# The out projection of a hybrid block as three products of split parts

## What was changed

The two out panels join the list of panels that are split, with four parts each of 2 x 128 rows and 512 columns. From the first of their parts on, room 2 isn't used. The merged rows are split too: ScalarE writes the high part to two thirds of the room of `yT`, and VectorE writes the low part over `mergedT` in place. TensorE makes 96 `fp32r` products of 512 columns a layer where it made 32 plain ones. `product`, `split_ready`, `prepared` and `lows` are the helpers of the other split panels.

```diff
--- before.py
+++ after.py
@@ -88,8 +88,8 @@
     "low_part": "w_lo",
     "mix_split": "mix_hi",
     "mix_low": "mix_lo",
-    "mix_rows_split": "rows_hi",
-    "mix_rows_low": "rows_lo",
+    "mix_rows_split": "rows_hi merged_hi",
+    "mix_rows_low": "rows_lo merged_lo",
     "split_multiplied": "half",
 }
 GROUP_OF.update({name: group for group, names in STEP_GROUPS.items() for name in names.split()})
@@ -342,6 +342,10 @@
     conv_a = room(0)
     with ExitStack() as inner:
         y_low = inner.enter_context(nc.sbuf_tensor("yT_low", [P, KD, SEQ], F32R))
+    with ExitStack() as inner:
+        y_split = inner.enter_context(nc.sbuf_tensor("yT_split", [P, 3, 4, SEQ], F32R))
+    merged_high = y_split[:, 1:3, :, :].rearrange("p n k t -> p (n k) t")
+    merged_low = top["hT_low"]
     yT = sb("yT", [P, 3, 4, SEQ])
     BRANCHES = (0, 1, 3, 2)
     BRANCH_ROOM = (0, 1, 2, 0)
@@ -398,7 +402,8 @@
 
     SPLIT_PANELS = ["a_c{}", "a_b{}", "i_q{}", "d_q{}", "g_f{}", "g_q{}", "g_i{}", "g_g{}", "m_q{}"]
     SPLIT_PANELS += [f"gate{{}}.{n}.{half}" for n in range(4) for half in range(2)]
-    BY_TOKEN = ("g_i{}", "g_g{}")
+    SPLIT_PANELS += ["out{}.0", "out{}.1"]
+    BY_TOKEN = ("g_i{}", "g_g{}", "out{}.0", "out{}.1")
     PARTS_IN_ALL = 4 * len(SPLIT_PANELS)
     first_part = {name: 4 * i for i, name in enumerate(SPLIT_PANELS)}
     FIRST_LATE = first_part["gate{}.1.1"] + 3
@@ -408,8 +413,10 @@
             rooms_ = ("a", "b", 10, 4, 5)
         elif i < FIRST_LATE:
             rooms_ = ("a", "b", 10)
+        elif i < first_part["out{}.0"]:
+            rooms_ = ("a", "b", 10, 2, 8, 9)
         else:
-            rooms_ = ("a", "b", 10, 2, 8, 9)
+            rooms_ = ("a", "b", 10, 8, 9)
         r = min(rooms_, key=lambda z: (last_user.get(z, -1), rooms_.index(z)))
         part_room.append(mix_high[:, "ab".index(r), :] if r in ("a", "b") else work_high[:, r, :])
         part_user.append((last_user.get(r, -1), r))
@@ -800,17 +807,21 @@
                     if (n, q) != (2, 0):
                         modulation_summed(pe, banks, MIX_MODULATIONS[l] + 4 * (n - 2) + q - 1)
             for half in range(2):
-                w, used = panel(f"out{l}.{half}")
                 for t in range(MT):
                     label = f"out_ready/{l}.{half}.{t}"
                     b = take(label)
-                    for k in range(KD):
-                        if k % 2 == 0:
-                            pe.wait_ge(*reached(f"merged/{l}.3.{k // 2}"))
-                        if (half, t, k) == (1, 1, KD - 1):
-                            norm_turned(f"ffn{l}", 0)
-                        ins = mm(b, top["mergedT"][:, k, t * P:(t + 1) * P], w[:, k, :], k, KD)
-                    ins.then_inc(*pe.mark(label, [used] if t else []))
+                    for h in range(4):
+                        i = first_part[f"out{{}}.{half}"] + h
+                        wh, wl, used = split_ready(l, i)
+                        pe.wait_ge(*reached(f"merged_lo/{l}.{h}"))
+                        for k in range(2):
+                            if (half, t, h, k) == (1, 1, 3, 1):
+                                norm_turned(f"ffn{l}", 0)
+                            ins = product(b, (merged_high[:, 2 * h + k, TOKENS[t]], merged_low[:, 2 * h + k, TOKENS[t]]),
+                                          (wh[:, k, :], wl[:, k, :]), (h, k) == (0, 0), (h, k) == (3, 1))
+                        if t and h < 3:
+                            ins.then_inc(*pe.mark(f"half/{l}.{i}"))
+                    ins.then_inc(*pe.mark(label, [f"half/{l}.{i}", used] if t else []))
             modulation_summed(pe, banks, MIX_MODULATIONS[l] + 7)
             ffn_tensor(l, f"ffn{l}")
 
@@ -1022,6 +1033,11 @@
                     a.wait_ge(*reached(f"ks_ready/{l}.1"))
             copy(high, whole, f"mix_hi/{l}.{i}")
 
+        def merged_split(l, q):
+
+            a.wait_ge(*reached(f"merged/{l}.3.{q}"))
+            copy(merged_high[:, 2 * q:2 * q + 2, :], top["mergedT"][:, 2 * q:2 * q + 2, :], f"merged_hi/{l}.{q}")
+
         highs_done = [0, 0]
 
         def prepared(l, form, h):
@@ -1197,6 +1213,11 @@
                 for q in range(4):
                     if (n, q) != (2, 0):
                         sigmoid_of(l, n, q)
+                    if n == 3 and q >= 2:
+                        merged_split(l, q - 2)
+            merged_split(l, 2)
+            merged_split(l, 3)
+            prepared(l, "out{}.1", 3)
             for t in range(MT):
                 squared(f"ffn{l}", t, x, f"x_mid/{l}.{2 + t}")
             ffn_act(a, l)
@@ -1393,6 +1414,11 @@
                 tt(g, take(label), g, ALU.mult, f"gated/{l}.{n}.{q}", ["read " + label])
                 tt(m, m, g, ALU.add, f"merged/{l}.{n}.{q}")
 
+        def merged_rest(l, q):
+
+            v.wait_ge(*reached(f"merged_hi/{l}.{q}"))
+            rows = slice(2 * q, 2 * q + 2)
+            tt(merged_low[:, rows, :], top["mergedT"][:, rows, :], merged_high[:, rows, :].bitcast(F32), ALU.subtract, f"merged_lo/{l}.{q}")
 
         def ffn_residual(l, t):
 
@@ -1663,10 +1689,16 @@
             for n in (2, 3):
                 for q in range(4):
                     merge(l, n, q)
+                    if n == 3 and q >= 2:
+                        merged_rest(l, q - 2)
+                    if (n, q) == (3, 3):
+                        merged_rest(l, 2)
+                        merged_rest(l, 3)
                     i = MIX_MODULATIONS[l] + 4 * (n - 2) + q
                     if (n, q) != (2, 0):
                         modulation_done(v, i - 1)
                     modulation_scaled(v, i)
+            lows(l, "out{}.1", 3)
             key, gain = f"ffn{l}", PA[:, 16 + 8 * l:24 + 8 * l]
             for half in range(2):
                 for t in range(MT):
@@ -3291,7 +3323,7 @@
         ring, top["ring_low"] = shared("ring", "ring_low", [P, RING, 2048])
         top["ring"] = ring
         x = top["x"] = sb("x", [P, MT, D])
-        top["hT"] = sb("hT", [P, KD, SEQ])
+        top["hT"], top["hT_low"] = shared("hT", "hT_low", [P, KD, SEQ])
         top["xn"], xn_low = shared("xn", "xn_low", [P, MT, D])
         top["xn_low"] = xn_low
         top["st"] = sb("st", [P, 24])
```

## The program it belongs to

```python
merged = gates[:, :, 0] * (branches[0] @ w_lift[0])
for n in range(1, N_BRANCH):
    merged = merged + gates[:, :, n] * (branches[n] @ w_lift[n])
x = x + merged @ w_out          # merged 256 x 1024, w_out 1024 x 1024, f32: the product that is changed

hf = rmsnorm(x, norm_ffn)
gate, up = jnp.split(hf @ ffn_w_up, 2, axis=-1)
return x + (jax.nn.silu(gate) * up) @ ffn_w_down
```

## The kernel as it stood

| | us |
|---|---|
| median of 3 runs | 2196.61 (2193.78 to 2199.01) |
| the profiled execution, its time | 2197.97 |
| the profiled execution, its span | 2196.2 |
| PE busy | 2123.7 (97%) |
| DVE busy | 1405.2 (64%) |
| ACT busy | 808.7 (37%) |
| PE busy from 386.7 to 413.5 us | 26.80 of 26.80 |
| DVE busy from 386.7 to 413.5 us | 9.71 of 26.80 |
| DVE busy from 377.2 to 386.7 us | 5.23 of 9.50 |
| granted TensorE clock, share of full speed | 0.987 |

### One profiled run, no edit

One profiled execution on the slowest core, in us unless ns is written; L12 is line 12 of the kernel. 1 busy time (PEld: TensorE's weight loads), 2 busy tenths in 40 slices (PEclk: granted clock), 3 DMA queues, 4 the chain that ended last, 5 costly groups with the idle time before them and its releaser, 6 DMA issues.

```text
span 2196.2 us, 35878 instructions
## 1 busy us (share of the span) xinstructions
PE 2123.7 (97%) x15097; PEld 1826.4 (83%) x15097; DVE 1405.2 (64%) x2329; ACT 808.7 (37%) x1025; POOL 59.1 (3%) x82
## 2 busy tenths in 40 slices
PE   7999999999999999999999999999999989999997
PEld 7987899799999868997999688876799977558996
DVE  5981677599658717775987287566677552545454
ACT  4553632244335526323343263321443312104432
POOL 0000000000000000000000000000200000000000
PEclk9999999999999999999999999999999999999999
DMA  8442347677454323577976231111676442205551
GB/s 249 154 172 96 115 171 252 232 240 238 154 168 164 135 100 134 194 252 247 307 243 198 80 115 43 37 40 40 217 259 219 143 151 95 71 16 167 192 181 69
DMA packets 209189, 348.65 MB, mean 159 GB/s; under 512 B 21923, under 2 KB 112986, under 8 KB 208645
## 3 DMA queue, kind: packets, MB, share of 16 engines
q1 hardware_dynamic: 194056, 290.96, 39.7%
q0 software_dynamic: 14720, 55.33, 7.3%
q10 hardware_dynamic: 252, 0.08, 0.0%
HBM read 345.30 MB, written 1.05 MB: 158 GB/s over the span
## 4 chain that ended last, share of the span: by engine, by line
PE 84%; DVE 10%; ACT 3%; DMA 1%; issue 1%; POOL 0%; SPq 0%; DVEq 0%; ACTq 0%
PE psum L447 35%; PE psum L847 30%; PE psum L484 16%; DVE G L1356 1%; DMA ring<-in_w_in_dram 1%; PE psum L825 1%; PE psum L542 1%; DVE wide_room L1356 1%; PE psum L556 1%; DVE ring_low L1356 1%; DVE x L1356 1%; DVE A L1356 1%; ACT A L950 0%; DVE A L1741 0%; DMA x1tok<-in_mod_w_dram 0%
## 5 line engine op out<-in xcount | busy, mean ns | idle before, releaser
L1226 DVE TENSOR_TENSOR ring_low<-ring,high_weights 128x2048 fp32r<-128x2048 f32 x124 | 284.2, 2292 | 131.0 <-ACT high_weights L1219 128.3
L847 PE MATMUL psum<-high_rows,high_weights 128*128 128x256 f32 x1280 | 361.6, 283 | 0.7 <-ACT xn L1247 0.7
L847 PE MATMUL psum<-high_rows,ring_low 128*128 128x256 f32 x1280 | 360.9, 282 | 0.0
L484 PE MATMUL psum<-mix_rows_high,ring_low 128*128 128x256 f32 x960 | 270.3, 282 | 0.0
L447 PE MATMUL psum<-hT,ring 128*128 128x128 f32 (+1 forms) x1552 | 251.7, 324 | 11.1 <-DVE x L1356 3.5
L447 PEld LDWEIGHTS psum<-hT,ring 128*128 128x128 f32 x1552 | 228.0, 194 | 32.8 <-issue 7.0
L847 PEld LDWEIGHTS psum<-high_rows,high_weights 128*128 128x128 f32 x1280 | 240.9, 188 | 3.4 <-issue 2.1
L847 PEld LDWEIGHTS psum<-high_rows,ring_low 128*128 128x128 f32 x1280 | 243.3, 190 | 0.0
L1219 ACT ACTIVATE high_weights<-ring 128x2048 fp32r<-128x2048 f32 x124 | 237.9, 1918 | 7.7 <-DMA ring<-in_ffn_w_dram 2.2
L484 PEld LDWEIGHTS psum<-mix_rows_high,ring_low 128*128 128x128 f32 x960 | 182.5, 190 | 0.0
L847 PE MATMUL psum<-x2T_low,high_weights 128*128 128x256 f32 x640 | 180.1, 281 | 0.0
(11 more groups left out here) (448 smaller groups left out, 3667.6 us busy)
## 6 DMA issues: line engine op xcount, KB each, us to landing
ring<-in_w_in_dram SPq DMA_DIRECT2D x36, 2048.0 KB, 8.0
ring<-in_ffn_w_dram SPq DMA_DIRECT2D x66, 1024.0 KB, 5.4
ring<-in_ffn_w_up_dram SPq DMA_DIRECT2D x44, 1024.0 KB, 6.3
A<-in_mod_w_dram POOLq DMA_DIRECT2D x40, 1024.0 KB, 7.2
ring<-in_ffn_w_down_dram SPq DMA_DIRECT2D x22, 1024.0 KB, 5.0
ring<-in_w_lift_dram SPq DMA_DIRECT2D x16, 1024.0 KB, 9.3
ring<-in_ab_w_in_dram SPq DMA_DIRECT2D x7, 2048.0 KB, 8.4
ring<-in_hy_w_in_dram SPq DMA_DIRECT2D x6, 2048.0 KB, 8.2
```

Source lines behind the costliest of these rows:

```text
L484: ins = pe.eng.matmul(out, lhs[a], rhs[b], start=first and n == 0, stop=last and n == 2)
L847: ins = pe.eng.matmul(out, lhs[a], rhs[b], start=first and n == 0, stop=last and n == 2)
L1226: v.eng.tensor_tensor(low, whole, high.bitcast(F32), ALU.subtract).then_inc(*v.mark(f"w_lo/{l}.{i}"))
```

## On the chip

Run time stayed within half a per cent, down by 0.18%.

The changed kernel takes 2193.88 us (median of 12 runs, 2189.59 to 2199.79) where the kernel before took 2198.25 us beside it: ratio 0.9982, 95% interval 0.9973 to 0.9990, so 4.4 us or, by the ratio, 0.18% faster. The two intervals overlap. A ratio is not the quotient of the two medians beside it and can differ from that in the fourth decimal.

The account below looks back on a forecast made before the run. TensorE was taken to bound the kernel where the change acts: 5.0 us saved by the products less 1.5 us of wait makes 3.5 us a layer, 7.0 us in all, so 2189.6 us, range 2184.5 to 2195.

Parts of the forecast that it names:

- The pace of the products: Out projection on TensorE: 96 split products take 22.6 us instead of 27.6, giving back 5.0 us a layer.
- The wait at the start: Start of the out projection: TensorE waits about 1.5 us a layer for the second pair of split merged rows.
- the landing of the first out panel: Load ahead of the last merges: asked for at 363.9 us, lands 11.1 us later, near 375.
- The whole kernel: Both layers together: 3.5 us saved a layer, 7.0 us in all, giving 2189.6 us.
- A gain of over 0.2%: Whole kernel: the case of being faster by over 0.2%, chance 0.72.
- the case within 0.2%: Whole kernel: the case of a time within 0.2% of the kernel before, chance 0.23.
- The other side: Late out panels: both in-order engines queue up, 8 us wait a layer, 2202.6 us; slower by over 0.2% had chance 0.05.
- The parts of the second panel: Second out panel in the out projection: its split parts should be ready before their products.

Follow-up runs that it names:

- second profile of the change: The changed kernel without an edit, run again beside the experiments against the kernel before: 2195.84 us, ratio 0.9994.

## Looking back

### Why the prediction was right in direction and range, and where its sum was too large

**The main cause.** The out projection as 96 short products instead of 32 plain f32 ones saves 4.56 us a layer: with the products alone, on operands that exist already, the stage from the second gate unit of the last branch to the first FFN product fell from 58.14 to 53.58 us, and the kernel from 2196.66 to 2188.00 us. The splits that feed the products give back a good part: with all splits and waits but plain products the kernel took 2201.21 us. In the stage they give it back as a wait of TensorE. ScalarE and VectorE take the first two parts of the out panel ahead of a merge; the panel lands only about 12 us after it is asked for, VectorE stands idle for 4.12 us, and all that follows in its queue comes late. With the same work but these parts behind the merge the wait fell to 0.4 us, the stage to 54.10 us and the kernel to 2190.12 us, while in the same series the change as it is took 2195.84 us, with a stage of 55.87 us.

**The pace of the products** was forecast as 27.6 us against 22.6 us, 5.0 saved. The pace held (72 records in 16.92 us, 0.235 us each). The stage gains 4.56 and not 5.0. From the start of the out projection to the turn of the normed rows the chain has 31 of the 32 plain products, 26.72 us; with the short ones it has 21.94 us, 4.78 less. The last product runs behind the turn, off the chain, so its saving doesn't count. The norm of the first tokens takes 5.0 us, from 403.94 to 408.92 us with the products alone, now as long as the 21 short products that run beside it (21 x 0.235 = 4.9 us), which costs under 0.1 us. The turn itself stands with 0.67 us instead of 0.45. The Trainium skill, "FP8 and Floating Point Precision", section "TensorE Precision Notes", says that true FP32 takes four passes through the array. If a short product is one such pass, an estimate by that rule is four short products to a plain one; the trace agrees roughly, with 26.72 / 31 = 0.862 us for a plain product of 512 columns and 0.235 for a short one, 3.7 times.

**The wait at the start** was forecast as 1.5 us a layer, by the right chain: late panel, two parts, merge, modulation, two parts, merge, row split. It measured 2.7 and 2.2 us in the first layer and 1.6 and 1.35 in the second, in two executions. The mis-sized term is the landing of the first out panel, taken as 11.1 us after it is asked for, the median of loads that had taken 10.7 to 12.3 us. In the first layer it took 12.09 and 11.65 us, in the second 10.98 and 10.76. The wait follows the landing almost one to one: in all four cases it is 1.5 us, plus what the landing took over 11.1 us, plus about 0.2 us.

**The clock** was not in the sum at all, and this is the step that failed. In the first profile of the change, the granted clock fell to 1.2 GHz for 3.4 us at the end of the 2.7 us wait, and the 66 records took 17.04 us where they take 15.50 at 2.4 GHz: 1.5 us more. With the splits alone it fell there again, 1.4 us behind a wait of 2.3 us (0.62 from 392.5 to 397 us); with a wait of 2.2 us in the second profile of the change it did not fall, nor with the shorter waits of the second layer, nor with 0.4 us or none. Each of these is a single execution, so the link between the wait and the fall is likely but not shown. The Trainium skill, "TensorE: Matmul & The Clock Gate", section "HAM oscillation", says that waits can send the array back to half rate, and that the penalty is half of the time spent there. An estimate by that rule is 1.7 us for 3.4 us; the trace agrees roughly, with 1.5.

**The whole kernel** was forecast 7.0 us faster; it was 4.4 us in the first series and 0.8 in the second. In the second profile of the change the terms close for the stages: 10.0 forecast for the products, less 0.9 that they didn't bring, less 3.6 of waits makes 5.5, and the stages gained 5.4 us. What is missing lies outside them, in code that no edit touches. The stretch between the two stages took 538.83 us before and 541.16 in that profile, the stretch behind the second 1183.04 and 1186.05: 5.3 us more, as much as the stages gained. It goes with the clock: added up in steps of 4 us, the share of it that was not granted in these two stretches is 19.8 us before and 24.8 us in that profile. (In the first profile of the change they took 5.5 us more, and the share is 28.3 us. The stretch ahead of the first stage, where the share was 8.5 us before and 6.8 in the second profile, was 1.65 us shorter.)

The mean clock of all runs says the same: it was 0.9873 over 24 runs of before and 0.9856 over 11 of the change, 0.0016 of 2197 us, which is an estimated 3.5 us of full-speed work. 5.4 - 3.5 = 1.9 us, beside 1.35 us between the means of the runs (2197.05 and 2195.70). For the kernel with the parts behind the merge the same account gives 8.2 - 1.3 = 6.9 us, beside 7.1. One stretch of 25 us in the second layer shows how much such falls differ: TensorE is busy for 23.16 us in each, and the granted clock is 0.93 in the kernel before (765 to 790 us), 0.86 in the second profile of the change (762 to 787 us) and 1.00 with the products alone (759 to 784 us).

Why the changed kernel meets more such falls there stays open; no run separated a cause from the mere shift in time. The profiles have a pattern that a next run could test: the three with a wait of over 2 us in the first layer lost 5.5, 5.3 and 4.7 us in the two untouched stretches against the kernel before, the one with a wait of 0.4 us lost 1.1, and the one without a wait gained 1.3.

**How good the forecast was.** The 2193.88 us lie in the range of 2184.5 to 2195, but on its slow side, and in part by luck: the second series gave 2195.84 us, outside it. A gain of over 0.2% had a chance of 0.72, and what came, ratios of 0.9982 and 0.9994, belongs to the case within 0.2%, which had 0.23.

**The other side**, both engines queued up so long that the kernel gets slower (a wait of 8 us a layer), did not come: no wait was over 2.7 us. The parts of the second panel, whose rooms are freed by the products, caused no wait.

### What to carry to other kernels

When a product is replaced by a cheaper one with prepared operands, look for the moment when each operand lands, and put its preparation behind the work of the same in-order queue that doesn't need it: here that order alone took a wait from 2.2 to 0.4 us, the two stages from 110.88 to 108.11 us and the kernel from 2195.84 to 2190.12 us. Compare such a change by its stage (58.14 to 55.87 us) before the whole span, as clock falls in untouched stages were as large as the gain. Behind two of the three waits of TensorE of over 2 us the clock fell, which in one of them cost a further 1.5 us.

### What the runs showed that was not expected

A fall of the granted clock to 1.2 GHz behind a TensorE wait of 2.7 us and one of 2.3 us (there with plain products), and none behind one of 2.2 us in the same stage of the change. The times of one kernel go with its mean clock, though loosely: over 12 runs of the change the time runs from 2189.59 us at a mean clock of 0.988 to 2199.79 us at 0.983. The kernel with the splits alone spreads over 10 us (2198.43 us at 0.989, 2208.91 at 0.983).
